# Order of GpSimd's casts and powers, and of the first loads, in a two-layer trunk kernel

## The diff under test

Three things are moved. In the first stage, GpSimd casts blocks 4, 5, 6 and 8 ahead of retention as before, and blocks 9, 10 and 11 in halves of two pieces, each followed by one of the powers of chunks 0, 1 and 2; the DMA casts of the output weights come behind chunk 2's powers (they stood behind block 11, after chunk 0's), and the taps move to chunks 2 and 3. On SyncE's queue the loads of group 1's rows are issued ahead of the first load of the output weights, which waits for their cast. And the casts of the second layer's units are issued behind the power of the first chunk of the output projection, where they stood behind the fourth, in the first stage (units 2 to 4) and in the second (11 to 14).

```diff
--- before.py
+++ after.py
@@ -1472,29 +1472,32 @@
                         N.up("fill", ("stbf", g))
                         p.wait_ge(s_fill, N.at("fill", ("stbf", g)))
                     if g == 0:
-                        for b in (4, 5, 6, 8, 9, 10):
+                        for b in (4, 5, 6, 8):
                             cast_block(("in0", 0, b))
                     if g == min(1, ng - 1):
                         casts(5, 11)
                         taps(9, 12)
                     for c in range(NCH):
                         for hh in range(2):
+                            if g == 0 and c < 3:
+                                cast_block(("in0", 0, 9 + c), 2 * hh, 2 * hh + 2)
                             power(r_rs[2 * (c % 2) + hh], 4, ("o", g, c, hh))
                             if g and c == 3 and hh == 0:
                                 power(n_rs[nx[0]], 4, nx)
-                        if g == 0 and c == 0:
-                            cast_block(("in0", 0, 11))
+                        if g == 0 and c == 2:
                             casts(0, 2)
-                        elif g == 0:
-                            taps(3 * c - 3, 3 * c)
+                            taps(0, 3)
+                        elif g == 0 and c == 3:
+                            taps(3, 9)
                     if g == 0:
                         power(n_rs[nx[0]], 4, nx)
-                    for c in range(NCH):
-                        power(o_rs[c], 1, ("op", 0, g, c))
+                    power(o_rs[0], 1, ("op", 0, g, 0))
                     if g == min(1, ng - 1):
                         casts(11, 15)
                     if g == 0:
                         casts(2, 5)
+                    for c in range(1, NCH):
+                        power(o_rs[c], 1, ("op", 0, g, c))
 
                 def layer1(g):
                     nx = after[1, g]
@@ -1503,9 +1506,9 @@
                     for c in range(NCH):
                         power(o_rs[c], 1, ("op", 1, g, c))
 
-                def cast_block(w):
-
-                    for n in range(4 * bnum[w], 4 * bnum[w] + 4):
+                def cast_block(w, i=0, j=4):
+
+                    for n in range(4 * bnum[w] + i, 4 * bnum[w] + j):
                         p.wait_ge(s_wst[n % 4], 16 * (n // 4 + 1))
                         p.wait_ge(*w_used(n - NWS))
                         p.wait_ge(s_wsv[n % NWS], 16 * (n // NWS))
@@ -1655,10 +1658,10 @@
                             q.wait_ge(s_sin, N.at("sin", (g + 1, 2)))
                         else:
                             q.wait_ge(s_qk, N.at("qk", (g, 3, NCH - 1)))
-                        wo_load(0, g, 0)
                         if g == 0 and ng > 1:
                             for c in range(NCH):
                                 x_load(1, c)
+                        wo_load(0, g, 0)
                         w_until(("in0", g, 10))
                         w_until(("in0", g, 11))
                         q.wait_ge(*full(("kTr", g, 3)))
```

## What the kernel has to compute

```python
def reference(x, mem, ...):
    mem_k, mem_v = split(rmsnorm(mem) @ w_mem_kv)
    for i in range(2):
        h = rmsnorm(x, norm_pre_g[i])
        if i == 0:   # h @ ret_w_in (1024 x 6144) -> q, k, v, xq, gate
            branch = groupnorm(chunkwise_retention(rotary(q), rotary(k), v))   # 8 heads
        else:        # h @ conv_w_in (1024 x 5632) -> u, g, xq, gate
            branch = silu(layernorm(causal_conv31(u * sigmoid(g))))
        xa = softmax attention of xq over mem_k, mem_v                         # 4 heads
        y = concat(branch, xa) * silu(gate)
        x = x + rmsnorm(y @ w_out[i], norm_post_g[i])                          # 2048 x 1024
    return x
```

## Where the time went without the edit

| what | us |
|---|---|
| time, median of 3 runs (lowest to highest) | 2606.84 (2604.86 to 2618.64) |
| profiled execution: its time / span of its slowest core | 2612.22 / 2610.7 |
| spans of the 8 cores | 2567.8 to 2610.7 |
| TensorE busy (share of the span) | 2287.9 (88%) |
| VectorE / ScalarE / GpSimd busy | 1255.6 / 1207.1 / 358.2 |
| chain that ended last: TensorE / DMA | 62% / 13% |
| GpSimd's first power for retention (chunk 0, first half) starts at | 171.99 |
| GpSimd issues the casts of the first output weights at | 181.22 |
| first output projection: its powers, chunks 0 to 3, at | 263.22, 273.26, 280.05, 286.40 |
| casts of the second layer's first three units issued at | 286.89 |
| casts of its next six units issued from | 317.89 |
| second output projection: its powers at | 442.89, 452.93, 459.71, 466.07 |
| casts of the last four units issued at | 466.64 |

### One profiled run, no edit

How to read it: one execution, slowest core, us unless ns; L and a number is a source line. 1 busy time by engine, 2 the same in 40 slices (tenths; PEclk the granted TensorE clock), 3 DMA queues, 4 the chain that set the end, 5 groups by cost and what they waited for, 6 DMA issues and landing times.

```text
span 2610.7 us, 47115 instructions; the slowest of 8 cores (2567.8 to 2610.7 us)
## 1 busy us (share of the span) xinstructions
PE 2287.9 (88%) x14656; PEld 1102.5 (42%) x14656; DVE 1255.6 (48%) x2943; ACT 1207.1 (46%) x2441; POOL 358.2 (14%) x351
## 2 busy tenths in 40 slices
PE   4764986589899999999998999899899989899998
PEld 2332443234344544444443444544444454544443
DVE  4342663224436666534436556642525655641624
ACT  4443163245461725445462553636354453635454
POOL 3242510000003021100003113100000313100000
PEclk8887998799999999999999999999999999999999
DMA  8989696884865333375665334446574533437573
GB/s 257 291 211 205 97 165 142 123 204 142 210 175 191 107 110 121 106 195 176 195 178 206 116 112 125 134 121 191 174 193 146 177 130 114 146 97 187 167 193 113
DMA packets 259375, 420.69 MB, mean 161 GB/s; under 512 B 36096, under 2 KB 126224, under 8 KB 256960
## 3 DMA queue, kind: packets, MB, share of 16 engines
q1 hardware_dynamic: 229360, 391.17, 51.9%
q0 software_dynamic: 26320, 20.20, 6.6%
q10 hardware_dynamic: 3456, 6.29, 0.7%
HBM read 392.73 MB, written 64.75 MB: 175 GB/s over the span
## 4 chain that ended last, share of the span: by engine, by line
PE 62%; DMA 13%; DVE 9%; ACT 6%; issue 5%; SPq 2%; POOL 2%; DVEq 0%; ACTq 0%; another core or an unknown queue 0%; POOLq 0%
PE psum L420 32%; PE psum L593 9%; PE psum L613 7%; PE psum L646 7%; DMA X<-ret_w_in 5%; DMA arena<-glu_s 3%; PE psum L429 2%; DMA arena<-wout_s 2%; DVE small L936 1%; POOL small L1450 1%; DVE state L957 1%; DMA glu_s<-glu 1%; PE psum L655 1%; PE psum L517 1%; ACT arena L1280 1%
## 5 line engine op out<-in xcount | busy, mean ns | idle before, releaser
L420 PE MATMUL psum<-hT,WS 128*128 128x512 bf16 x4096 | 939.1, 382 | 24.5 <-ACT yT L1260 15.0
L420 PEld LDWEIGHTS psum<-hT,WS 128*128 128x128 bf16 x4096 | 398.0, 98 | 486.4 <-issue 48.3
L420 PE MATMUL psum<-WS,hT 128*128 128x512 bf16 x1792 | 412.0, 386 | 26.3 <-ACT WS L1173 14.0
L1450 POOL TENSOR_TENSOR small<-small,mhalf 128x4 f32<-128x4 f32 (+1 forms) x148 | 118.9, 803 | 2107.2 <-DVE small L830 1581.2
L420 PEld LDWEIGHTS psum<-WS,hT 128*128 128x128 bf16 x1792 | 175.1, 99 | 237.1 <-issue 47.6
L593 PE MATMUL psum<-arena,yT 128*128 128x512 bf16 x1024 | 237.6, 392 | 37.9 <-DMA arena<-wout_s 35.8
L613 PE MATMUL psum<-arena,yT 128*128 128x512 bf16 x1024 | 230.2, 387 | 12.8 <-ACT yT L1260 12.8
L646 PE MATMUL psum<-arena,WD 128*32 128x512 bf16 x3072 | 191.4, 393 | 44.8 <-DMA arena<-glu_s 44.6
L1008 DVE SCALAR_TENSOR_TENSOR glu<-arena,psum 128x512 bf16<-128x512 f32 x96 | 65.8, 685 | 317.6 <-ACT arena L1357 316.2
L1161 ACT ACTIVATE junk<-psum 128x1024 bf16<-128x1024 f32 x64 | 65.3, 1021 | 297.2 <-PE psum L593 179.6
L429 PE MATMUL psum<-ident,arena 128*128 128x128 bf16 x1408 | 104.3, 222 | 80.7 <-DVE state L957 44.5
(11 more groups left out here) (104 smaller groups left out, 2640.9 us busy)
## 6 DMA issues: line engine op xcount, KB each, us to landing
WS<-win_s SPq DMA_DIRECT2D x688, 256.0 KB, 5.6
arena<-glu_s SPq DMA_DIRECT2D x384, 135.0 KB, 4.2
X<-ret_w_in SPq DMA_DIRECT2D x48, 512.0 KB, 10.1
arena<-wout_s SPq DMA_DIRECT2D x48, 512.0 KB, 7.1
X<-x SPq DMA_DIRECT2D x32, 512.0 KB, 8.8
out<-X SPq DMA_DIRECT2D x32, 512.0 KB, 3.1
arena<-wout_s SPq DMA_DIRECT2D x16, 896.0 KB, 6.0
glu_s<-glu SPq DMA_DIRECT2D x72, 128.5 KB, 4.2
```

The costliest lines, as they stand in the source:

```text
L420: ins = t.matmul(out, lhsT=lhs(k), rhs=rhs(k), start=(k == 0), stop=(k == 7))
L1450: p.tensor_tensor(out=x, in0=x, in1=mhalf[:, 0:n], op=ALU.pow).then_inc(s_rstd, 1)
```

## Forecast, written ahead of the run

In the first 545 us the DMA engines, not TensorE, were taken to bound the kernel. Terms of 4 + 15 + 14 = 33 us led from 2606.84 to about 2574 us; predicted 2575 us, range 2555 to 2598.

## Timing with the edit

New time over old: 0.9895, so faster.

With the change the kernel takes 2592.78 us (median of five runs), beside 2610.45 us for the kernel before on the same chip. One of the five, at 2735.22 us, fell into a state in which one die is slower, and the ratio to the kernel before, 0.9895 with an interval of 0.9855 to 0.9935, leaves it out; the other four lie between 2570.69 and 2596.93. So the kernel is some 1% faster: 27 us by the ratio, 17 to 38 by its interval, 17.7 between the two medians. The profiled execution took 2592.78 us, 19.4 less than the one before; the spans of its cores are 2542.1 to 2591.2.

The account below looks back on a forecast made before the run.

Parts of the forecast that it names:

- first term: Before the first output projection: retention ends some 20 us earlier, mostly hidden behind the output weights' cast; x loaded ahead saves 4 us.
- second term: First layer, second row group: casts start some 23 us earlier, competing less with weight loads and output weights; 15 us counted.
- third term: Convolution's stretch: last four units leave 23 us sooner; first glu read stays crowded, second falls from 18.70 towards 4 us; 14 us.
- feared way to the other side: Output weights' cast starts some 6 us later, early casts slow next loads as much as they relieve; 2622 us; slower 0.05.

## Afterwards

### Why the prediction was right, and which of its terms were not

**The main cause.** The kernel is some 1% faster (ratio 0.9895, interval 0.9855 to 0.9935) because GpSimd issues the DMA casts of the second layer's weights some 23 us sooner (0.5 us behind the first power of the projection beside them, before 23.7), while two output projections of the first layer run beside which the DMA engines stood idle (share 0.00 in both stretches), so that these casts take less from the loads behind them. With these casts alone moved the ratio was 0.9898, the whole gain; with all the rest of the change but not this it was 1.0001, none. The prediction, 2575 us within 2555 to 2598, had this cause and counted 15 + 14 = 29 us for it; the stretches behind the two projections lost 9.9 + 20.6 = 30.5 us (here and below means over the eight cores of one profile of each kernel). The remaining 4 us of the prediction's 33 came out as a loss, one reason why the measured median, 2592.78 us, lies near the upper end of the range.

**The first term, 4 us gained, had the wrong sign.** The prediction held that group 0's retention would end some 20 us earlier, that this would be hidden behind the cast of the first layer's output weights, and that loading group 1's rows in a gap ahead of that cast would save 4 us. The gap is there (DMA share 0.41 from 172 to 181 us in the kernel before); what this load saves was not tried by itself. The hiding came true: retention's last power came 11.7 us sooner (94.9 us after GpSimd's first block cast, before 106.5), and TensorE's wait for the output weights grew from 16.6 to 44.0 us. With that cast left out of both kernels nothing is hidden, and the same reordering brings the first projection's power 8.7 us sooner. But the step "whose cast cannot start before the last gate block is cast, near 181 us" took the time of that block's cast as given by its loads. In the new order GpSimd casts the last gate block in halves between the powers of the third chunk, so it waits for retention, and the output weights' cast behind it waits for one power more. From the first block cast to the issue of the output weights' cast it was 73.4 us before and 82.0 after. Some of that came back (61.4 instead of 66.0 us from the issue to the projection's first matmul; that group 1's rows were loaded by then is a likely reason, not shown), and the projection's first power came 4.7 us later instead of 4 sooner. The size is uncertain, but the sign holds: in the three profiles with this reordering and that cast the power came 155.7 to 157.9 us after the first block cast, in the three without the reordering 151.3 to 152.5.

**The second term, 15 us from the three input blocks cast beside the first projection, measured 9.9.** With the second layer's casts moved alone it was 13.0. The mechanism held: the second group's output projection waited 3.8 us for its weights instead of 11.4. The reason given for not counting all 23 us held too: the next six blocks' casts still wait for the rotations (the halves of q and k that GpSimd adds), 28.8 us after the last power of the first projection, before 29.3.

**The third term, 14 us in the convolution's stretch, measured 20.6.** With only the last four casts early (two input blocks and the second layer's output weights) it was 17.6. The prediction let the first read of the convolution's stored input (glu) stay crowded, and it did: TensorE waited 18.2 us for it, before 20.8. It had the read of the third convolution block come near an uncrowded 4 us (the median of all such reads in the kernel before is 4.2), and under-counted what that gives. The third block had waited 10 to 16 us on the eight cores and waits for none now, and the stretch behind the first convolution lost 18.0 us. That is more than the waits that went (14.6 us). Some 1.7 us of the difference is the clock: on the slowest core before, behind TensorE's wait of 10.28 us, the granted clock was 0.51 while the third block ran (the lower of its two levels, 1.2 GHz), and the block took 3.61 us; at 1.00 (2.4 GHz), with no wait ahead of it, it takes 1.91. That crowding is the cause, and not weights that come too late, was shown by issuing two thirds of these bytes behind the second convolution block: the first convolution then came 18.3 us sooner, and on the slowest core waits of 17.88 and 9.81 us for glu reads appeared right behind the late casts.

**The sum.** 4.0 us more up to the first block cast, where both programs do the same, then 4.7 more, 9.9 less, 20.6 less, and 2.4 more in the long rest, where a difference of that size is within the spread: 19.4 us less, beside 19.6 less in the mean span (2583.8 to 2564.2). The prediction's 33 us are 13.6 more: 8.7 for the first term, 4.0 for the start and 2.4 for the rest, less 1.5 for the two terms of the casts. That these two, one 5 us too large and the other 7 too small, come so near together is luck. The kernel with these casts alone moved lacks the loss of the first term, but its ratio, 0.9898, cannot be told from 0.9895: the whole time does not resolve so little.

**The feared way to the other side** was that the output weights' cast starts some 6 us later and that the early casts slow the next stage's loads by as much as they relieve. The first half came true (8.6 us later); the second did not: group 1's rotations ended no later (28.8 us behind the last power of the first projection, before 29.3), and the first convolution came no later either (42.8 us behind the last power of the second, before 45.4).

**The Trainium skill** ("DMA: Bandwidth & Descriptors", sections "Queues, rings and completion order" and "SWDGE vs HWDGE vs iDMA") says that DMAs issued from GpSimd and from SyncE go through the same 16 engines of a core, and that each engine takes turns between the queues packet by packet. The trace agrees as far as it shows: with casts in flight the glu reads on the chain took 16.50 to 21.94 us in the kernels before and after and up to 23.25 in the one with the late casts, beside a median of 4.1 to 4.2 over the whole run, though SyncE's queue issues them and GpSimd's the casts. How the engines take turns no run here shows.

### What to carry to other kernels

Look for windows in which the DMA share is near zero while the compute engine is full, and pull bulk transfers that do not depend on that work into them; the gain is read from the waits in the saturated stretch behind, not from the window. A queue that works in program order sets when a bulk transfer begins, so put the issue as early in that order as its data allows, and check what an instruction put ahead of it waits for. Shortening a chain that runs beside a saturated transfer may only lengthen the wait for the transfer; leave the transfer out once to see which of the two holds the end.

### What the runs showed of the hardware

With the DMA engines equally busy, casts from DRAM to DRAM wrote a third of the bytes per second that staging loads and saves moved. In the kernel before, the cast of the output weights ran alone from 181 to 206 us (SyncE, whose next load waits for it, issued nothing from 172.92 to 205.93 us) and moved 98 GB/s at a DMA share of 0.97; the window shortly ahead of it, with staging loads and saves, shows 287 GB/s at a share of 0.98 (the last two columns):

```profile
160.00:172.00 12.00, 0.00 (x0) 0.00 (x0) 0.00 (x0) 0.00 (x0) 4.13 (x5) 0.50 0.98 287
```

The trace counts a cast by what it writes: GpSimd's queue moved 20.20 MB in all, and the casts write 19 blocks of 1 MiB, 19.92 MB (its few small loads of constants are the rest). Even by the float32 bytes that are read, the engines move less (196 GB/s). One unit of 2 MiB written took 24.63 us on the chain before and 24.21 after. Whether the cast or the way from DRAM to DRAM costs this, no run separates.

A wait of TensorE for data cost more than itself. On cores 0, 3 and 5 of the kernel before, behind waits of 15.24, 14.67 and 10.28 us, the granted clock was 0.50, 0.54 and 0.51 in the 5 us in which the third convolution block ran, and the block took 3.60 to 3.61 us, against 1.91 at 1.00.

The start of the program differs from profile to profile by as much as the first term of this change was worth: the first block cast, up to which all the kernels do the same, came at 103.0 to 107.0 us over the cores' means, and its time spread over the cores by 2 to 4 us (one standard deviation). Stretches that begin at an event of the trace resolved 5 to 10 us which the whole time did not.
